# Seven half-size block products in place of eight for the value projection of a hybrid decoder step

### Which function is being tuned?

```python
h = x * (1 + sc1) + sh1
fq, fk, fv, fg, sq, sk, sv, xr, xg = jnp.split(h @ w_in, IN_SPLITS, axis=-1)
...
logf = jax.nn.log_sigmoid((fg + b_fgate).astype(jnp.float32))
f_cum = jnp.cumsum(jnp.concatenate([past_fox_logf.astype(jnp.float32), logf], axis=1), axis=1)
fox = fox_attention(fq, ..., fv, ...)
sb = stick_breaking_attention(sq, ..., sv, ...)
...
mix = jnp.concatenate([fox, sb, lru], axis=-1) @ w_out
x = layer_norm(DN_ALPHA * x + g1 * mix, ln1_g, ln1_b)
...
ffn = (jax.nn.gelu(uc) * ub) @ w_down
```

### What does the change do?

Tokens and model dimensions are each cut in two halves; the two weight matrices (`fv` with the gates, and `sv`) are each cut in two halves of model dimensions. That is a 2 by 2 by 2 block product. It is computed in Winograd's form of seven products, M1 to M7, each of 512 tokens by 512 dimensions by 384 columns: 28 steps of four matmuls of 128 by 128 by 384 (390 with gates). VectorE forms four sums of tokens (S1 to S4, 2048 elements in each partition) and four of weights (T1 to T4, 1536 elements in each), in dead space or in place. M2 is accumulated onto M1 in PSUM; ScalarE copies M1 and M1+M2 out, and VectorE adds the twenty other steps to the values in SBUF, those of M7 twice. The mask is applied by ScalarE to the stick-breaking values alone. The sample's values come from two products in place of three. The weights come in four units of 0.8 MB in place of three of 1 MB.

```diff
...
+VK = KT // 2
+VT = TT // 2
...
-SAMPLE_V = (6, 14, 18)
+V_STEPS = [("M1", 0, 0), ("M1", 1, 1), ("M2", 0, 0), ("M1", 2, 2), ("M2", 1, 1), ("M1", 3, 3), ("M2", 2, 2), ("M2", 3, 3)]
+V_STEPS += [("M6", t, b) for t, b in enumerate((4, 5, 0, 1))]
+V_STEPS += [("M4", t, b) for t, b in enumerate((2, 3, 4, 5))]
+V_STEPS += [("M7", t, b) for t, b in enumerate((0, 1, 2, 3))]
+V_STEPS += [("M5", 0, 4), ("M5", 1, 5), ("M3", 0, 4), ("M5", 2, 3), ("M3", 1, 5), ("M5", 3, 4), ("M3", 2, 3), ("M3", 3, 4)]
+V_AT = {(product, t): n for n, (product, t, _) in enumerate(V_STEPS)}
+V_DONE = {product: 1 + V_AT[product, VT - 1] for product in ("M1", "M2", "M3", "M4", "M5", "M6", "M7")}
+V_SUMS = ("S1", "S2", "T3", "T1", "S3", "T2", "T4", "S4")
+SUM_AT = {name: 1 + n for n, name in enumerate(V_SUMS)}
+V_ACT = V_DONE["M2"]
...
-    return VC if u == 0 else UC
+    return W + H if u < 2 else W
...
+        s2 = area_p[:, 0:VK * VT * P].rearrange("p (k n) -> p k n", k=VK)
+        s1 = area_p[:, VK * VT * P:2 * VK * VT * P].rearrange("p (k n) -> p k n", k=VK)
+        t3 = area_p[:, 5 * TT * NQ - 1024 + 380:5 * TT * NQ - 1024 + 380 + VK * W].rearrange("p (k n) -> p k n", k=VK)
...
-                return v_mm, TT * (g + 1)
+                return v_mm, (V_DONE["M6"], V_DONE["M4"], V_DONE["M5"], V_DONE["M3"])[g]
...
+        def v_taken(n):
+
+            return (v_act, n + 1) if n < V_ACT else (v_dve, n - V_ACT + 1)
+
+        def v_bank_free(bank, steps):
+
+            return v_taken(max(n for n, (_, _, b) in enumerate(V_STEPS[:steps]) if b == bank))
+
+        def v_wide(product):
+            return product in ("M1", "M2", "M4", "M6")
...
+            def sample_values():
+
+                dve.wait_ge(vs_mm, 1)
+                v.tensor_scalar(v_smp, ps[:, 7, 0:2 * WT], 1.0 / 32, None, ALU.mult)
+                step(v.tensor_scalar(fg[:, TT], ps[:, 7, 8:8 + H], 1.0 / 32, None, ALU.mult))
                 dve.sem_inc(vs_out, 1)
+                step(v.tensor_tensor(fg[:, TT], fg[:, TT], v_of("b_fgate"), ALU.add))
+                step(v.tensor_scalar(fg[:, TT], fg[:, TT], -1.0, None, ALU.mult))
+                v.tensor_scalar(fsp[:, TT], fg[:, TT], BIG, None, ALU.min).then_inc(sf_clip, 1)
+
+            def sample_gate():
+
+                dve.wait_ge(sf_log, 1)
+                step(v.tensor_tensor(fsp[:, TT], fsp[:, TT], fg[:, TT], ALU.max))
+                step(v.tensor_scalar(small[:, OUT["s_logf"]], fsp[:, TT], -1.0, None, ALU.mult))
...
-            for n in range(1, 3 * TT, 2):
-                u, t = n // TT, n % TT
+            def add(name, out, one, other, op):
+
+                assert name == V_SUMS[sums[0]]
+                if sums[0]:
+                    dve.wait_ge(sum_ready, sums[0])
+                v.tensor_tensor(out, one, other, op).then_inc(sum_ready, 1)
+                sums[0] += 1
+
+            sums = [0]
+            early_keys, late_keys = slice(0, VT * P), slice(VT * P, TT * P)
+            w11, w21, w12, w22 = [unit("v", g) for g in range(4)]
+            low, high = slice(0, VK), slice(VK, KT)
+            add("S1", s1, hT[:, low, late_keys], hT[:, high, late_keys], ALU.add)
+            add("S2", s2, s1, hT[:, low, early_keys], ALU.subtract)
+            dve.wait_ge(*unit_full("v", 2))
+            dve.wait_ge(*unit_full("v", 3))
+            add("T3", t3, w22, w12, ALU.subtract)
+            dve.wait_ge(*unit_full("v", 0))
+            dve.wait_ge(smp_mm, 2)
+            add("T1", w12, w12, w11[:, :, 0:W], ALU.subtract)
+            dve.wait_ge(*unit_done("k", 2))
+            add("S3", hT[:, low, late_keys], hT[:, low, early_keys], hT[:, low, late_keys], ALU.subtract)
+            sample_values()
+            dve.wait_ge(v_mm, V_DONE["M1"])
+            add("T2", w11[:, :, 0:W], t3, w11[:, :, 0:W], ALU.add)
+            sample_gate()
+            dve.wait_ge(v_mm, V_DONE["M2"])
+            add("T4", w21, w11, w21, ALU.subtract)
+            add("S4", hT[:, high, early_keys], hT[:, high, early_keys], s2, ALU.subtract)
+
+            def take_product(n):
+
+                product, t, b = V_STEPS[n]
                 dve.wait_ge(v_mm, n + 1)
-                bank = ps[:, n % 6, 0:v_cols(u)]
-                if u == 0:
-                    v.tensor_copy(fg[:, t], bank[:, UC:VC])
-                v.tensor_scalar(vals[:, t, u * UC:u * UC + UC], bank[:, 0:UC], v_of("valid")[:, t:t + 1], None, ALU.mult).then_inc(v_dve, 1)
+                if n == V_ACT:
+                    dve.wait_ge(v_act, V_ACT)
+                else:
+                    dve.wait_ge(v_dve, n - V_ACT)
+                bank = ps[:, b, 0:W]
+                row, gates = ps[:, b, W:W + H], fg[:, VT + t]
+                fox_late, sb_early, sb_late = vals[:, VT + t, 0:W], vals[:, t, W:2 * W], vals[:, VT + t, W:2 * W]
+                if product == "M6":
+                    v.tensor_tensor(gates, gates, row, ALU.add)
+                    v.tensor_tensor(sb_early, sb_early, bank, ALU.add).then_inc(v_dve, 1)
+                if product == "M4":
+                    v.tensor_tensor(gates, gates, row, ALU.subtract)
+                    v.tensor_tensor(fox_late, sb_early, bank, ALU.subtract).then_inc(v_dve, 1)
+                if product == "M7":
+                    v.tensor_tensor(fox_late, fox_late, bank, ALU.add)
+                    v.tensor_tensor(sb_late, sb_early, bank, ALU.add).then_inc(v_dve, 1)
+                if product == "M5":
+                    v.tensor_tensor(sb_late, sb_late, bank, ALU.add).then_inc(v_dve, 1)
+                if product == "M3":
+                    v.tensor_tensor(sb_early, sb_early, bank, ALU.add).then_inc(v_dve, 1)
+
+            between = {8: [(sample, 2)], 11: [(sample, 3)], 13: [(sample, 4)], 15: [(forget_gates, 0)], 16: [(sample, 5)],
+                       17: [(forget_gates, 1)], 18: [(sample, 6)], 21: [(forget_gates, 2)], 25: [(head_scores, 0)],
+                       27: [(head_stick, 0), (sample, 7, 0)]}
+            for n in range(V_ACT, len(V_STEPS)):
+                take_product(n)
...
+            def only_valid(n):
+
+                product, t, _ = V_STEPS[n]
+                t += VT if product == "M5" else 0
+                act.wait_ge(*v_taken(n))
+                a.activation(vals[:, t, W:2 * W], vals[:, t, W:2 * W], ACT.Copy, scale=v_of("valid")[:, t:t + 1]).then_inc(v_valid, 1)
+
+            between = {0: [(sample_logs,), (sample_copy, 0)], 3: [(sample_copy, 1)]}
-            for n in range(0, 3 * TT, 2):
-                u, t = n // TT, n % TT
+            def only_valid(n):
+
+                product, t, _ = V_STEPS[n]
+                t += VT if product == "M5" else 0
+                act.wait_ge(*v_taken(n))
+                a.activation(vals[:, t, W:2 * W], vals[:, t, W:2 * W], ACT.Copy, scale=v_of("valid")[:, t:t + 1]).then_inc(v_valid, 1)
+
+            between = {0: [(sample_logs,), (sample_copy, 0)], 3: [(sample_copy, 1)]}
+            for n in range(V_ACT):
+                product, t, b = V_STEPS[n]
                 act.wait_ge(v_mm, n + 1)
-                bank = ps[:, n % 6, 0:v_cols(u)]
-                if u == 0:
-                    a.activation(fg[:, t], bank[:, UC:VC], ACT.Copy)
-                a.activation(vals[:, t, u * UC:u * UC + UC], bank[:, 0:UC], ACT.Identity, scale=v_of("valid")[:, t:t + 1]).then_inc(v_act, 1)
+                if product == "M1":
+                    a.activation(fg[:, VT + t], ps[:, b, W:W + H], ACT.Copy)
+                    a.activation(vals[:, t, W:2 * W], ps[:, b, 0:W], ACT.Copy).then_inc(v_act, 1)
+                else:
+                    a.activation(fg[:, t], ps[:, b, W:W + H], ACT.Copy)
+                    a.activation(vals[:, t, 0:W], ps[:, b, 0:W], ACT.Copy).then_inc(v_act, 1)
                 for do, *args in between.get(n, ()):
                     do(*args)
+            sample_gate_logs()
+            sample_exponentials()
+            forget_logs()
+            only_valid(V_AT["M5", 0])
+            only_valid(V_AT["M5", 1])
+            only_valid(V_AT["M3", 0])
+            pv_rows(0)
+            only_valid(V_AT["M5", 2])
+            only_valid(V_AT["M3", 1])
             head_first(0)
+            only_valid(V_AT["M3", 2])
+            only_valid(V_AT["M3", 3])
...
-                    pe.wait_ge(v_act, TT * 3 // 2 - 1 + s)
-                    pe.wait_ge(v_dve, TT * 3 // 2 - 2 * (1 - s))
+                    for bank in range(3 * s, 3 * s + 3):
+                        pe.wait_ge(*v_bank_free(bank, len(V_STEPS)))
...
             def sample_v(u):
 
-                w = unit("v", u)
-                pe.wait_ge(*((qb_out, 1), (d_top_ready, 1), (d_zt, 1))[u])
-                for k in range(KT):
-                    j = k % 4 * 32
-                    last = mm(ps[j:j + 32, 6, 0:v_cols(u)], hT[:, k, SMP:SMP + 1].to_broadcast([P, 32]), w[:, k], start=k < 4, stop=k >= 4, skip_group_check=True)
+                if u:
+                    pe.wait_ge(smp_out, 1)
+                else:
+                    pe.wait_ge(qb_out, 1)
```

(158 more changed lines are left out.)

### What did one profiled run look like?

One profiled execution on the slowest core, in us unless ns is written; L12 is line 12 of the kernel. 1 busy time (PEld: TensorE's weight loads), 2 busy tenths in 40 slices (PEclk: granted clock), 3 DMA queues, 4 the chain that ended last, 5 costly groups with the idle time before them and its releaser, 6 DMA issues.

```text
span 499.6 us, 9078 instructions; the slowest of 8 cores (496.2 to 499.6 us)
## 1 busy us (share of the span) xinstructions
PE 469.6 (94%) x3929; PEld 382.1 (76%) x3929; DVE 194.5 (39%) x512; ACT 131.5 (26%) x312; POOL 21.5 (4%) x15
## 2 busy tenths in 40 slices
PE   2799999999999999999999899999999999999991
PEld 1455695666666587888887777777989999999991
DVE  1111430339875000122024788784378222222253
ACT  1122560124162110010104655552041111111123
POOL 1000000119010000000000000000000000000000
PEclk9999999999999999999999999999999999999997
DMA  8999999660073040201104955450669999999921
GB/s 212 301 328 305 343 316 339 180 188 24 1 214 123 14 103 1 84 1 35 51 1 100 312 197 165 163 162 35 194 190 276 298 292 297 292 283 300 295 74 42
DMA packets 14008, 89.09 MB, mean 178 GB/s; under 512 B 1744, under 2 KB 2400, under 8 KB 4368
## 3 DMA queue, kind: packets, MB, share of 16 engines
q1 hardware_dynamic: 13104, 81.34, 52.8%
q0 software_dynamic: 864, 7.17, 5.1%
HBM read 87.12 MB, written 1.38 MB: 177 GB/s over the span
## 4 chain that ended last, share of the span: by engine, by line
PE 89%; DVE 4%; DMA 3%; ACT 2%; issue 1%; SPq 0%; DVEq 0%
PE ps L1242 17%; PE ps L1134 17%; PE ps L1390 16%; PE ps L1402 8%; PE ps L1069 6%; PE ps L1366 3%; PE ps L1137 3%; DMA area_h<-in_x 3%; PE ps L1262 2%; PE ps L1214 2%; PE ps L1309 2%; PE ps L1050 2%; PE ps L1283 2%; PE ps L1266 2%; PE ps L1116 1%; PE ps L1287 1%
## 5 line engine op out<-in xcount | busy, mean ns | idle before, releaser
L1242 PE MATMUL ps<-ring,area_h 128*128 128x256 f32 (+1 forms) x384 | 86.5, 383 | 1.1 <-ACT area_k L889 1.1
L1134 PE MATMUL ps<-area_h,ring 128*64 128x342 f32 (+1 forms) x768 | 85.0, 380 | 0.0
L1242 PEld LDWEIGHTS ps<-ring,area_h 128*128 128x128 f32 x384 | 71.9, 190 | 13.8 <-issue 1.9
L1134 PEld LDWEIGHTS ps<-area_h,ring 128*64 128x64 f32 x768 | 53.4, 136 | 29.5 <-issue 4.7
L1390 PE MATMUL ps<-area_k,ring 128*128 128x131 f32 (+1 forms) x640 | 73.4, 275 | 0.0
L1390 PEld LDWEIGHTS ps<-area_k,ring 128*128 128x128 f32 x640 | 72.6, 191 | 0.0
L1402 PE MATMUL ps<-area_h,ring 128*128 128x129 f32 x352 | 40.9, 275 | 0.0
L1402 PEld LDWEIGHTS ps<-area_h,ring 128*128 128x128 f32 x352 | 40.1, 192 | 0.0
L1069 PE MATMUL ps<-area_h,area_k 128*128 128x342 f32 x96 | 33.4, 492 | 3.7 <-DVE area_h L451 3.7
L801 DVE TENSOR_SCALAR area_p<-area_v,vec 128x131 f32<-128x131 f32 x22 | 6.4, 289 | 70.5 <-ACT area_v L1012 70.4
L1069 PEld LDWEIGHTS ps<-area_h,area_k 128*128 128x128 f32 x96 | 18.6, 204 | 15.7 <-issue 9.6
(11 more groups left out here) (260 smaller groups left out, 587.7 us busy)
## 6 DMA issues: line engine op xcount, KB each, us to landing
ring<-in_w_up SPq DMA_DIRECT2D x22, 1024.0 KB, 7.1
ada_ring<-in_w_ada SPq DMA_DIRECT2D x12, 1024.0 KB, 13.9
area_h<-in_w_ada SPq DMA_DIRECT2D x12, 1024.0 KB, 6.5
ring<-in_w_down SPq DMA_DIRECT2D x11, 1024.0 KB, 7.1
area_h<-in_x SPq DMA_DIRECT2D x8, 513.0 KB, 14.2
ring<-in_w_out SPq DMA_DIRECT2D x4, 1024.0 KB, 6.6
ring<-in_w_q SPq DMA_DIRECT2D x3, 1024.0 KB, 18.1
ring<-in_w_k SPq DMA_DIRECT2D x3, 1024.0 KB, 14.8
```

What stands on the lines that cost most here:

```text
L1134: last = mm(ps[j * HD:j * HD + HD, b + bank, off:off + cols], w[:, k, half + h * HD:half + h * HD + HD], hT[:, k, j * (HK - 1) + at:j * (H ...
L1242: last = mm(ps[:, n % 6, 0:v_cols(u)], hT[:, k, t * P:t * P + P], w[:, k], start=k == 0, stop=k == KT - 1)
```

### How fast was the old version?

| | before |
|---|---|
| measured time, median of 3 | 504.3 us |
| profiled execution, its own time | 501.37 us |
| profiled execution, span of the slowest core | 499.6 us |
| spans of the 8 cores | 496.2 to 499.6 us |
| granted TensorE clock of the cores | 0.994 to 0.998 |
| TensorE busy | 469.6 us (94%) |
| VectorE busy | 194.5 us (39%) |
| ScalarE busy | 131.5 us (26%) |

### What did the forecast say?

The prediction took TensorE to bound the kernel where the change acts: 504.3 us less 10.7 us of matmul columns plus 1.0 us of short waits gave 494.6 us, with a range of 492.8 to 498.0 us.

### Faster or slower?

Change in run time: -1.4%.

The changed kernel takes 496.56 us (median of 7 runs, 495.63 to 498.73) against 504.03 us for the kernel before (8 runs); the ratio is 0.9859, with a 95% interval of 0.9841 to 0.9877. That is 7.5 us less.

A forecast was written before the change was run, and what follows sets the result against it.

The forecast's parts named there:

- Fewer matmul columns, 10.7 us: Value products on TensorE: streamed columns fall from 49,536 to 43,392 (12.4%), busy time from 86.5 to 75.8 us.
- Eight sums and 24 additions on VectorE stay hidden: Value stage: some 17 us of sums and 14 us of additions on VectorE leave TensorE ahead only in spots.
- I allow 1 us for short waits: TensorE waits 1.0 us in all, where the sample's chain queues on VectorE and at the last bank before the second head.
- The later stages only shift earlier: Stages after the value products: they start earlier and add no term to the forecast time.
- The strongest way to a slower kernel, sums in line with the products (510 us): Value products: TensorE waits for nearly all 17 us of VectorE's sums, about 510 us; chance of slower 0.04.

### Why was the prediction right in the main term and off by 2 us?

The measured outcome, 504.03 to 496.56 us, has two parts of opposite sign: 11.0 us fewer in the stage of the value products, and about 3.9 us (2.6 us of waiting and on average 1.3 us of a halved TensorE clock) given back just behind it: 7.1 us together, where the time fell by 7.5. The forecast was 494.6 us, with a range of 492.8 to 498.0 us.

- **Fewer matmul columns, 10.7 us: right.** The prediction counted 49,536 columns before and 43,392 after and scaled the group's busy time. The stage from the first to the last value matmul went from 94.47 to 83.48 us in all cores, 11.0 us. With one of the seven products computed twice, so that the columns were as many as before, the stage took 93.80 us: a product of 16 matmuls of 384 columns costs 10.32 us, in full. So it is the number of columns that gives the saving, not fewer bank handovers or copies; beside it stand only 0.7 us, most of them in fewer and wider matmuls.
- **Eight sums and 24 additions on VectorE stay hidden: right.** The sums took 16.2 us (17 were estimated), an addition 0.55 us (0.6). In the trace no value matmul waits for one of them. One reading behind this was wrong and did no harm: the prediction gave the weight sum T2 four to seven steps of TensorE ahead of its reader, product M6. It has two, since it overwrites weights that product M1 still needs, and it was ready 3.1 us before M6 began, in every core.
- **"I allow 1 us for short waits": the step that failed, in size and in place.** Nothing was lost inside the stage, where the prediction looked for it first: TensorE has no gap there in any core. At the last bank before the second head, the other place it named, TensorE waits 0.37 us, and it waited 0.34 us before. The loss came right behind: the change also put the first head's stick sums (3.5 us of VectorE) ahead of the sample's small reduction, which TensorE needs next. TensorE stood still for 2.50 us in all cores. With that order put back, and all else as changed, the wait was gone and cores 4 to 7 gained 10.9 us over the kernel before; with that order put into the kernel before, they lost 4.05 us. At that place VectorE's list of work has `(sample, 7, 0), (head_stick, 0)` in the kernel before and `(head_stick, 0), (sample, 7, 0)` in the changed one; the prediction says nothing of this swap.
- **The clock was no term of the sum.** After the standstill the granted clock was 0.50 (1.2 GHz) in six of eight cores, for 3 to 7 us, and cost 1.4 to 2.7 us there. With matmuls on constants in the standstill, and the sample's products starting as late as before, no core fell to 0.50 there, and six cores took 165.3 us from the first value matmul to the output projection, where the changed kernel took 165.3 to 167.9 us, 166.6 on average. So the wait of 2.5 us cost about 3.9 us on average. The Trainium skill, page "TensorE: Matmul & The Clock Gate", section "What's actually happening", says that the throttled state is the default and that activity lifts it; these runs agree, with 0.50 in six of eight cores after 2.50 us idle and in none of eight where matmuls filled them.
- **"The later stages only shift earlier": right but for that seam.** From the last value matmul to the output projection the changed kernel took 81.78 to 84.45 us, and with the order put back 79.22 us; the kernel before took 79.19 us. From there to the end all cores took 150 to 153 us in both.
- **The strongest way to a slower kernel, sums in line with the products (510 us), did not happen.** The trace has no wait for a sum. The tightest, T2, was ready 3.1 us before its reader, the next, T4, 8.0 us.

One more spread is in the profiled run of the changed kernel: on its slowest core the stage of the values began at 177.24 us, where the cores before had begun at 172.0 to 174.7 us. The chain there runs through loads of inputs whose code the change does not touch, and the other seven cores began at 172.2 to 176.2 us. Why that core was late stays open; its start, 3.7 us later than that of the slowest core before, is the main reason why that page's span is only 4.2 us shorter.

### What carries over to other kernels?

Here a stage that TensorE bounds without gaps paid for every streamed column and for little else, so a product saved by sums is worth its columns if the sums fit into another engine's idle time and each is ready before its reader; the tightest here had 3.1 us to spare. When a change rewrites the lists of side work between the steps, compare the order of each engine's list with what the next consumer on the busiest engine waits for: the loss here came from a swap of two entries, not from the 30 us of added work. And price a standstill of TensorE with its clock: filling it with idle matmuls returned a third of the loss here even where the wait itself could not be shortened.

### What did the runs show of the hardware?

- A standstill of 2.50 us halved the clock in six of eight cores and left it at full in two; 2.45 us did so in seven of eight (the kernel before with the two entries swapped), and so did 2.3 to 2.5 us with one product computed twice. In the changed kernel the fall came between 1.2 us before TensorE went on and 0.6 us after. A wait of 2.06 us for a weight load, in the keys' stage of core 4 of the changed kernel, did the same: 16 instructions took 3.36 us there, and 1.96 us after no wait in the kernel before. On core 7 of the changed kernel a wait of 2.04 us at the same place left them at 1.96 us. What decides between cores was not tested.
- Each of the two instructions of a 384-column float32 matmul cost 322.5 ns back to back (10.32 us for 32 of them), which is as much as two cycles of 2.4 GHz for each of 384 columns (320 ns) and 2.5 ns more. The Trainium skill, page "TensorE: Matmul & The Clock Gate", section "Wait — 56ns, not 53.3ns?", gives about 2.5 ns as the fixed cost of a matmul at full clock; the 322.5 ns from the difference of the two stages agree.
- A float32 sum of 2048 elements on VectorE took 2.29 us, one of 1536 elements 1.76 us, and an addition of 384 elements with one operand in PSUM 0.55 us.
